# Hybrid attention and state-space layer on eight cores: the two gates' projections moved from the projection stage into the attention stage

## The chip, the cores and the metric

The kernel runs as one program on the 8 cores (two dies of four) of one Trainium2 chip. The metric is the device time in microseconds of the slowest core. TensorE does the matrix products, VectorE and ScalarE the element-wise work on what they leave in PSUM, GpSimd reads and writes SBUF alone, SyncE issues most DMAs. Each engine works its own queue in the order in which the program was written, and waits only where a semaphore is named.

## The reference, cut to what matters

```python
h = jnp.einsum('bld,df->blf', x, w_in)               # one projection, six parts
q, k, v, g_attn, u, g_ssm = jnp.split(h, ...)        # each 1024 columns
attn = attend(heads(q), k_h, v_h)                    # three dilated windows, 16 heads of 64, merged
y, s_re, s_im = s5_ssm(u, ...)                       # diagonal complex state space, a scan over positions
z = jax.nn.gelu(y)
z = z * jax.nn.sigmoid(z @ w_glu + b_glu)
branches = concatenate([attn * silu(g_attn), z * silu(g_ssm)], axis=-1)
out = layer_norm(DN_ALPHA * x + einsum('blf,fd->bld', branches, w_out) + b_out)
```

The two gates are g_attn and g_ssm: two products of x (2048 positions a core, 2048 inputs) with 1024 columns each, and silu. They are needed only where the branches are multiplied, after the attention and after the GLU. A short batch of sample tokens (16 a core) goes the same way.

## The kernel before

Each core has 2048 own positions (`TC`). The program is a row of blocks with a barrier of all engines between them (`run` and `run_block`): `ProjAll` with `Tables` and `BiasTable`; `ProjOwn` with `Ssm`; `Glu`; `Attn`; the attention of the sample tokens; the output projection with the layer norm. Inside a block several classes write their instructions for each engine as generators that yield a time, and `weave` always lets the one with the lowest time go on: those times set each engine's order, nothing else does.

`ProjOwn` works through a list of items (kind, chunk, r, ft). An item is 16 products of 128x128 weights with 512 positions, added up in one of two PSUM banks; at the end of each group stands a small one (kind `xq`, `xg`, ...) of 16 products with the 16 sample columns. q, k and v are copied out by ScalarE; for the gates (kinds `g` and `s`) ScalarE takes a tanh of half the bank and VectorE makes (tanh + 1) times the bank, which is twice the silu. The result goes to DRAM (`GT`, `GST`). There are 194 items; `rate` = 74 / 194 spreads them over the 72 units of `Ssm`, whose VectorE work is a chain: two multiplications out of PSUM, a sum, four scans, the carry.

`Attn` has 16 heads of 24 chunks. A chunk g is: `scores` (TensorE, 512 columns of keys x queries into a bank of scores), Exp (ScalarE), multiplication with the bias table (`times`, on VectorE; on GpSimd for every eighth chunk), `values` (TensorE, 512 columns, added to four banks of sums). TensorE issues scores(g) and then values(g - 3) (`LA` = 3); there are four banks of scores, and scores(g) waits for the Exp of chunk g - 4. When a head ends, ScalarE takes four Ln of the denominators (`logs`, one [64, 512] each) and one Exp of them all, VectorE copies the sums out (`leave`) and multiplies (`normalise`), GpSimd multiplies with the gate (`gate`), which was loaded from DRAM. The first two `values` of the next head wait for the Ln and the copies, since they overwrite those banks. The branch lies in SBUF (`brA`).

## Time and profile before

| | us |
|---|---|
| median of 3 runs (lowest to highest) | 2877.32 (2804.17 to 2881.78) |
| the profiled execution | 2799.42 |
| its span, slowest core (6) | 2797.8 |
| 0 to 852: ProjAll, Tables, BiasTable | 852 |
| 852 to 1617: ProjOwn with Ssm | 765 |
| 1617 to 1736: end of Ssm, Glu | 119 |
| 1736 to 2264: Attn | 528 |
| 2264 to 2512: sample attention | 248 |
| 2512 to 2798: output projection | 286 |

The stages are cut where the lines of the trace change. They follow one another on every engine, so the time is the sum of the stages. The profiled execution is 5 us below the lowest of the runs.

### The profile page before, as it was taken

Reading aid. Unit: us, or ns where it says so; the run is one execution under the profiler, and the core shown is the slowest. Engines: PE = TensorE matmul, PEld = TensorE weight load, DVE = VectorE, ACT = ScalarE, POOL = GpSimd, SP = SyncE. Lnnn points to the kernel's source line nnn. Section 1 sums busy time; section 2 is a strip of 40 time slices with the busy share of each in tenths; the row PEclk is TensorE's granted clock in tenths of the full one; section 3 lists DMA queues with packets and bytes.
Section 4 is the critical chain, followed back from the end, with each engine's and each line's share of the span. In section 5 each row is a group of like instructions: output and inputs, shape, how many; then the busy total and the mean of one; then the engine's idle time right before and its main releaser. Section 6 shows DMA issues by size and latency. Waiting matters only on the chain. (4 is left out here: it accounts for less than half of the span.)

```text
span 2797.8 us, 42731 instructions; the slowest of 8 cores (2763.7 to 2797.8 us)
## 1 busy us (share of the span) xinstructions
PE 2300.0 (82%) x14071; PEld 1168.8 (42%) x14071; DVE 1244.2 (44%) x2312; ACT 733.5 (26%) x1195; POOL 798.5 (29%) x1147
## 2 busy tenths in 40 slices
PE   5768999689996989999999937788888844659997
PEld 2323444334443445455545423444444434544442
DVE  0542545525401555354656526465555611115665
ACT  0112212354111112112112113555556511111111
POOL 1104778777721344100000000122222221111222
PEclk9888999899997999999999968555555555559998
DMA  9577763254924766555535343433332266643332
GB/s 157 101 128 156 167 135 100 71 109 116 194 56 125 189 139 179 156 133 133 118 87 137 84 108 105 124 87 99 107 85 86 49 118 184 173 136 108 136 136 79
DMA packets 343943, 341.93 MB, mean 122 GB/s; under 512 B 244096, under 2 KB 292272, under 8 KB 334320
## 3 DMA queue, kind: packets, MB, share of 16 engines
q1 hardware_dynamic: 326048, 231.91, 29.8%
q0 software_dynamic: 13072, 92.62, 18.1%
q10 hardware_dynamic: 4608, 14.68, 1.9%
q8 instruction: 117, 1.92, 0.3%
q14 instruction: 98, 0.80, 0.1%
HBM read 301.47 MB, written 113.35 MB: 148 GB/s over the span
## 5 line engine op out<-in xcount | busy, mean ns | idle before, releaser
L322 PE MATMUL ps<-big 128*128 128x512 bf16 (+2 forms) x6304 | 1311.9, 366 | 137.2 <-DMA big<-wft 39.9
L322 PEld LDWEIGHTS ps<-big 128*128 128x128 bf16 (+1 forms) x6304 | 575.6, 99 | 816.3 <-issue 203.7
L1006 POOL TENSOR_TENSOR big<-big 128x4 f32<-128x4 f32 (+6 forms) x768 | 338.2, 440 | 112.5 <-POOL big L1006 5.0
L455 ACT ACTIVATE big<-ps 128x512 bf16<-128x512 f32 (+1 forms) x200 | 171.5, 863 | 603.2 <-PE ps L322 446.1
L1806 DVE TENSOR_TENSOR big<-big 128x512 bf16<-128x512 bf16 x336 | 194.8, 594 | 231.4 <-ACT big L1776 228.8
L1776 ACT ACTIVATE big<-ps 128x512 bf16<-128x512 f32 x384 | 225.7, 597 | 218.1 <-PE ps L1740 165.8
L2120 PE MATMUL ps<-big 128*128 128x512 bf16 (+1 forms) x1088 | 249.3, 383 | 13.7 <-DMA big<-b_out 13.7
L1764 PE MATMUL ps<-big 128*128 128x128 bf16 (+1 forms) x832 | 155.0, 330 | 86.6 <-DVE big L1806 43.3
L1806 POOL TENSOR_TENSOR big<-big 128x512 bf16<-128x512 bf16 x48 | 61.8, 1288 | 463.4 <-ACT big L1776 463.4
L2120 PEld LDWEIGHTS ps<-big 128*128 128x128 bf16 (+1 forms) x1088 | 101.0, 98 | 144.0 <-issue 32.7
L636 POOL CAST big<-big 128x512 bf16<-128x512 f32 (+1 forms) x66 | 97.5, 1483 | 221.0 <-ACT big L596 209.0
L596 ACT ACTIVATE big<-ps 128x512 f32<-128x512 f32 (+2 forms) x130 | 63.4, 494 | 367.7 <-PE ps L322 291.6
L330 POOL DMA_DIRECT2D big<-wft x40 | 21.8, 546 | 433.7 <-PE ps L322 379.3
L1740 PE MATMUL ps<-big 64*128 64x256 bf16 x432 | 140.3, 408 | 0.0
L986 DVE CAST big<-ps 16x512 bf16<-16x512 f32 x16 | 10.9, 679 | 289.3 <-PE ps L802 289.3
L1764 PEld LDWEIGHTS ps<-big 128*128 128x128 bf16 x832 | 68.1, 126 | 165.7 <-issue 165.7
L1001 DVE TENSOR_TENSOR big<-big 128x1024 f32<-128x1024 f32 (+1 forms) x96 | 126.6, 1319 | 12.5 <-DVE big L970 5.5
L2177 POOL TENSOR_TENSOR big<-big 128x1024 f32<-128x1024 f32 (+1 forms) x17 | 57.6, 3387 | 207.3 <-DVE big L2152 207.3
L1293 DVE TENSOR_TENSOR_SCAN big<-big 128x128 f32<-128x128 f32 x256 | 107.6, 483 | 12.6 <-DVE big L1284 12.4
L1737 PE MATMUL ps<-big 64*128 64x128 bf16 x336 | 91.8, 311 | 13.1 <-DMA big<-QT 13.1
L1956 PE MATMUL ps<-big 128*128 128x128 f32 x224 | 54.4, 424 | 57.1 <-DMA big<-ck 57.1
L579 ACT ACTIVATE big<-ps 128x512 bf16<-128x512 f32 x64 | 38.2, 597 | 218.7 <-PE ps L322 215.6
(179 smaller groups left out, 2369.3 us busy)
## 6 DMA issues: line engine op xcount, KB each, us to landing
big<-xq POOLq DMA_DIRECT2D x15, 2048.0 KB, 19.1
big<-wft POOLq DMA_DIRECT2D x48, 512.0 KB, 7.9
UT<-big SPq DMA_DIRECT2D x128, 128.0 KB, 2.2
big<-UT SPq DMA_DIRECT2D x32, 512.0 KB, 7.6
big<-xr SPq DMA_DIRECT2D x16, 1024.0 KB, 6.2
y_o<-big POOLq DMA_DIRECT2D x16, 1024.0 KB, 4.6
VS<-big SPq DMA_DIRECT2D x64, 192.0 KB, 2.6
big<-VS SPq DMA_DIRECT2D x16, 768.0 KB, 7.7
```

The costliest lines, as they stand in the source:

```text
L322: inst = e.matmul(out, lhsT=lhsT, rhs=rhs, start=kt == 0, stop=kt == 15)
L455: e.activation(out=dst, in_=src, func=AF.Copy).then_inc(self.out["a"], 1)
L636: e.tensor_copy(out=dst, in_=src).then_inc(self.cast, 1)
L1001: self.c.step(self.k.nc.vector.tensor_tensor(out=out, in0=a, in1=b, op=MUL))
L1006: self.pc.step(self.k.nc.gpsimd.tensor_tensor(out=o, in0=a, in1=b, op=op))
L1293: e.tensor_tensor_scan(out=Q[:, x, 1:129], data0=k.rot[:, 0, g:g + 1].to_broadcast([128, 128]), data1=v[:, x, :], initial=self.carry[:, g: ...
L1737: e.matmul(self.part(out, d, 0, 1), lhsT=self.keys(h, d, sg, r), rhs=self.queries(h, d, sg, sg + 1, r), start=True, stop=True)
L1740: inst = e.matmul(self.part(out, d, 0, 2), lhsT=self.keys(h, d, sg, r), rhs=self.queries(h, d, sg, sg + 2, r), start=True, stop=True)
L1764: inst = e.matmul(self.sums(d, s0, s1, r, r % 4), lhsT=va, rhs=cols, start=d == 16 and kb >= 0 and r < 4, stop=True, skip_group_check=True)
L1776: e.activation(out=self.E[g % self.NE], in_=self.sb[g % len(self.sb)], func=AF.Exp, scale=SCALE).then_inc(self.e_done, 1)
L1806: e.tensor_tensor(out=self.P[g % self.NP].rearrange("p (j c) -> p j c", j=2), in0=self.E[g % self.NE].rearrange("p (j c) -> p j c", j=2), ...
L2120: e.matmul(ps[0:NT, :], lhsT=lhsT, rhs=wo3[:, ft, c], start=ft == 0, stop=False)
```

## The change

`ProjOwn` keeps k, v and q: 114 items, `rate` = 74 / 114. The 80 items of the gates go to a new class, `ProjGate`, which is woven with `Attn` into one block, and `Attn` now stands before `Glu`. x therefore stays in SBUF during the attention. `ProjGate` has one PSUM bank; `Attn` gives up one of its four banks of scores. A gate item starts every 5 chunks and is issued in four quarters of 4 products, one quarter a chunk; each product group of the next item waits until VectorE (or ScalarE, for the sample columns) has emptied the bank. In 24 chunks there are four full items and one of sample columns. In `Attn`, TensorE now issues values(g - 3) before scores(g), and with three banks scores need no wait of their own; the Ln of a finished head stand one Exp earlier, its last Exp stays where it was; VectorE's copies stand one multiplication earlier. The gate of attention is no longer stored and loaded; the branch is stored to DRAM (`BRA`, two heads at a time) and loaded whole (1024 x 2048 bf16, 4 MB) at the end of `Glu`.

```diff
...
+        M.top = x_end
+        gates = ProjGate(k, banks[7])
+        run(k, Attn(k, banks[0:3], banks[3:7], gates), gates)
         M.top = base
         k.brS = M.bf(8, TC)
+        k.brA = M.bf(8, TC)
         keep = M.top
         run(k, Glu(k))
-        M.top = keep
-        k.brA = M.bf(8, TC)
-        keep = M.top
-        run(k, Attn(k))
...
-        for kind in ("q", "g", "s"):
-            for ft in range(8):
-                items += [(kind, 3, r, ft) for r in range(4)] + [("x" + kind, 3, 0, ft)]
+        for ft in range(8):
+            items += [("q", 3, r, ft) for r in range(4)] + [("xq", 3, 0, ft)]
...
+        e.dma_start(out=k.brA, in_=k.BRA.rearrange("(f p) c -> p f c", p=128)).then_inc(self.bra_in, 16)
+        e.wait_ge(self.bra_in, 16)
...
+    def when(self, i):
+        j, m = divmod(i, 5)
+        return 24 * j + 5 * m + 0.5
...
+    def pe(self):
+        k, e = self.k, self.k.nc.tensor
+        for i, (kind, ft, r) in enumerate(self.items):
+            w = i // 5
+            for kt in range(16):
+                if kt % 4 == 0 and kind[0] != "x" or kt == 0:
+                    yield self.when(i) + kt // 4
+                if kt == 0:
+                    if i:
+                        self.done(e, i - 1)
+                    if i % 5 == 0:
+                        e.wait_ge(self.wt_in[w % 3], 16 * (w // 3 + 1))
+                rhs, out = (k.XTs3[:, kt, :], self.bank[:, 0:NS]) if kind[0] == "x" else (k.x[r][:, kt, :], self.bank)
+                inst = e.matmul(out, lhsT=self.wt[w % 3][:, kt, :], rhs=rhs, start=kt == 0, stop=kt == 15)
+            inst.then_inc(self.full, 1)
...
+            yield self.when(i) + (3.6 if kind[0] != "x" else 0.6)
...
+            e.activation(out=self.th[n % 2], in_=self.bank, func=AF.Tanh, scale=0.5).then_inc(self.th_done, 1)
...
+            yield self.when(i) + 4.1
...
+            e.scalar_tensor_tensor(out=dst, in0=self.th[n % 2], scalar=1.0, in1=self.bank, op0=ADD, op1=MUL).then_inc(self.out["d"], 1)
...
             yield g
+            if g >= self.LA:
+                self.values(e, (g - self.LA) // 24, (g - self.LA) % 24)
             if g < 24 * NH:
                 self.scores(e, g // 24, g % 24)
-            if g >= self.LA:
-                self.values(e, (g - self.LA) // 24, (g - self.LA) % 24)
...
-        if g >= n:
-            e.wait_ge(self.e_done, g - n + 1)
+        assert n == self.LA
...
             yield g + 1
+            if g % 24 == self.LA - 1 and g > 24:
+                self.logs(e, g // 24 - 1)
...
             if g % 24 == self.LA and g > 24:
-                self.logs(e, g // 24 - 1)
+                self.reciprocals(e, g // 24 - 1)
```

ScalarE's queue from the last chunks of one head into the next, before (L1776 is the Exp of a chunk, L1791 the Ln, L1793 the last Exp of a head):

```order
L1776 ACTIVATE big<-ps 128x512 x24
L1791 ACTIVATE big<-ps 64x512 x4
L1793 ACTIVATE big<-big 64x2048
L1776 ACTIVATE big<-ps 128x512 x24
L1791 ACTIVATE big<-ps 64x512 x4
```

And with the change (L1897 is the Exp of a chunk, L1912 the Ln, L1917 the last Exp of a head, L1691 the tanh of a gate, L1686 the copy of its sample columns):

```order
L1897 ACTIVATE big<-ps 128x512 x2
L1686 ACTIVATE big<-ps 128x16
L1897 ACTIVATE big<-ps 128x512 x5
L1912 ACTIVATE big<-ps 64x512 x4
L1897 ACTIVATE big<-ps 128x512 x2
L1917 ACTIVATE big<-big 64x2048
L1691 ACTIVATE big<-ps 128x512
L1897 ACTIVATE big<-ps 128x512 x5
```

The four Ln now stand two Exps earlier than the head's last Exp, and the first tanh of the new head stands right behind that Exp, ahead of the Exps of the next five chunks.

TensorE's queue at the same place, before (L1761 and L1764 are `values`, L1737 to L1740 `scores`):

```order
L1761 MATMUL ps<-big 128x4x16 x8
L1737 MATMUL ps<-big 128x128
L1738 MATMUL ps<-big 128x128
L1737 MATMUL ps<-big 128x128
L1738 MATMUL ps<-big 128x128
L1764 MATMUL ps<-big 128x128 x4
```

And with the change (L1880 and L1883 are `values`, L1856 and L1857 `scores`, L1676 the gates' projection):

```order
L1880 MATMUL ps<-big 128x4x16 x8
L1856 MATMUL ps<-big 128x128
L1857 MATMUL ps<-big 128x128
L1856 MATMUL ps<-big 128x128
L1857 MATMUL ps<-big 128x128
L1676 MATMUL ps<-big 128x512 x4
L1883 MATMUL ps<-big 128x128 x4
```

`values` now stand ahead of `scores`, and a quarter of a gate item (four products of 512 columns) stands behind the `scores` of four chunks in a row; then one chunk has none.

VectorE's queue there, with the change (L1930 is `times`, L1954 `leave`, L1962 `normalise`, L1709 what empties the gates' bank):

```order
L1930 TENSOR_TENSOR big<-big 128x512 x7
L1954 COPY big<-ps 64x512 x4
L1930 TENSOR_TENSOR big<-big 128x512
L1709 SCALAR_TENSOR_TENSOR big<-big,ps 128x512
L1930 TENSOR_TENSOR big<-big 128x512 x4
L1962 TENSOR_TENSOR big<-big 64x512 x4
L1709 SCALAR_TENSOR_TENSOR big<-big,ps 128x512
```

The operation that empties the gates' bank is new in this row of work; it waits for the tanh, and the multiplications of the next four chunks stand behind it.

## Rows read from the trace of the kernel before

**Rows 1.** Spans and granted clock of the cores and dies.

```profile
core 6: 2797.8 us, clock 0.811
...
die 0 (median of its cores): 2789.6 us, clock 0.812
die 1 (median of its cores): 2784.2 us, clock 0.814
```

**Rows 2.** Busy time by stage: PE, PEld, DVE, ACT, POOL, clock, DMA, GB/s.

```profile
852.00:1617.00 765.00, 703.23 (x4711) 372.10 (x4709) 387.92 (x863) 135.54 (x266) 110.97 (x98) 0.95 0.53 135
1617.00:1736.00 119.00, 67.99 (x372) 33.51 (x372) 53.80 (x96) 29.71 (x51) 0.53 (x1) 0.76 0.42 99
1736.00:2264.00 528.00, 421.41 (x3024) 219.53 (x3024) 287.11 (x464) 290.23 (x465) 128.76 (x64) 0.50 0.32 90
```

**Rows 3.** TensorE's groups, 852 to 1624 us.

```profile
L322 PE MATMUL ps<-big 128*128 128x512 bf16 x2555 | 588.4, 390 | 23.4 <-ACT big L596 12.4 <-DVE big L606 11.0
...
L322 PE MATMUL ps<-big 128*128 128x16 bf16 x512 | 17.7, 170 | 7.5 <-ACT big L596 6.4 <-DVE big L606 1.0
```

**Rows 4.** Timeline, ScalarE, end of the first stage: start, duration.

```profile
820.69 0.60 ACT L455 ACTIVATE big<-ps 128x512 bf16<-128x512 f32 x1 [2.86 <-PE ps L322]
824.15 0.60 ACT L455 ACTIVATE big<-ps 128x512 bf16<-128x512 f32 x1 [2.86 <-PE ps L322]
...
843.01 0.18 ACT L455 ACTIVATE big<-ps 128x16 bf16<-128x16 f32 x1 [0.22 <-PE ps L322]
843.42 0.18 ACT L455 ACTIVATE big<-ps 128x16 bf16<-128x16 f32 x1 [0.22 <-PE ps L322]
```

**Rows 5.** TensorE's waits, 852 to 1617 us.

```profile
PE ps L1205 <- DMA big<-UT: 20.2, 1, 20.2
PE ps L322 <- ACT big L596: 18.9, 7, 6.4
PE ps L322 <- DVE big L606: 12.0, 13, 3.7
```

**Rows 6.** VectorE's groups, 852 to 1624 us.

```profile
L1293 DVE TENSOR_TENSOR_SCAN big<-big 128x128 f32<-128x128 f32 x256 | 107.6, 483 | 12.6 <-DVE big L1284 12.4
...
L1278 DVE TENSOR_TENSOR big<-ps,big 128x512 bf16<-128x512 f32 x64 | 44.0, 687 | 113.3 <-PE ps L1205 113.3
L606 DVE SCALAR_TENSOR_TENSOR big<-big,ps 128x512 bf16<-128x512 bf16 x64 | 43.9, 686 | 104.6 <-ACT big L579 104.5
```

**Rows 7.** TensorE's waits in the attention.

```profile
PE ps L1764 <- DVE big L1806: 43.3, 15, 3.1
PE ps L1764 <- DVE big L1830: 33.1, 15, 2.2
```

**Rows 8.** Timeline of the attention, 1898 us on.

```profile
1898.75 0.61 PE L1740 MATMUL ps<-big 64*128 64x256 bf16 x2
1899.19 0.42 DVE L1806 TENSOR_TENSOR big<-big 128x512 bf16<-128x512 bf16 x1 [0.66 <-ACT big L1776]
...
1899.29 0.61 PE L1761 MATMUL ps<-big 128*128 128x32 bf16 x12
1899.51 0.60 ACT L1776 ACTIVATE big<-ps 128x512 bf16<-128x512 f32 x1 [0.48 <-PE ps L1740]
...
1899.83 0.60 PE L1740 MATMUL ps<-big 64*128 64x256 bf16 x2
```

**Rows 9.** Timeline, the end of a head.

```profile
1908.40 2.48 DVE L1830 COPY big<-ps 64x512 f32<-64x512 f32 x4
1908.91 2.05 ACT L1791 ACTIVATE big<-ps 64x512 f32<-64x512 f32 x4
...
1910.35 0.58 PE L1764 MATMUL ps<-big 128*128 128x128 bf16 x4 [2.21 <-DVE big L1830]
...
1911.06 1.91 ACT L1793 ACTIVATE big<-big 64x2048 f32<-64x2048 f32 x1
```

**Rows 10.** Timeline, GpSimd's gate multiplication.

```profile
1918.45 5.61 DVE L1806 TENSOR_TENSOR big<-big 128x512 bf16<-128x512 bf16 x5
...
1918.66 4.11 POOL L1846 TENSOR_TENSOR big<-big 64x2048 bf16<-64x2048 f32 x1 [1.29 <-DVE big L1838]
...
1923.20 0.59 PE L1764 MATMUL ps<-big 128*128 128x256 bf16 x2 [2.91 <-DVE big L1806]
```

**Rows 11.** Windows of single stretches, columns as in Rows 2.

```profile
2512.00:2515.40 3.40, 2.40 (x6) 0.87 (x7) 0.00 (x0) 0.00 (x0) 0.00 (x0) 0.50 1.01 424
2515.40:2518.80 3.40, 3.40 (x10) 1.21 (x9) 0.00 (x0) 0.00 (x0) 0.00 (x0) 0.54 0.88 371
2518.80:2530.00 11.20, 11.20 (x51) 4.52 (x50) 2.06 (x3) 0.00 (x0) 0.00 (x0) 1.00 0.00 1
...
1589.00:1609.00 20.00, 17.84 (x126) 9.38 (x124) 12.20 (x28) 2.47 (x6) 0.00 (x0) 1.00 0.07 27
...
1617.00:1628.00 11.00, 3.14 (x28) 2.90 (x28) 5.94 (x11) 3.61 (x7) 0.00 (x0) 0.67 0.12 48
```

**Rows 12.** ScalarE's groups in the attention.

```profile
L1776 ACT ACT_TABLE_LOAD x1 | 1.3, 1283 | 9.5 <-PE ps L1738 9.5
```

**Rows 13.** Timeline, ScalarE, from Exp (L832) to Sin (L833).

```profile
111.76 0.25 ACT L832 ACTIVATE big<-big 128x64 f32<-128x64 f32 x1
112.03 1.28 ACT L833 ACT_TABLE_LOAD   x1
```

**Rows 14.** DMA issues: count, KB each, median us to landing.

```profile
big<-xr SPq DMA_DIRECT2D x16, 1024.0 KB, 6.2
...
GST<-big SPq DMA_DIRECT2D x8, 512.0 KB, 4.7
...
big<-GST SPq DMA_DIRECT2D x4, 1024.0 KB, 7.1
```

More of the change, by code:

```diff
@@ L1612, in pool, with __init__, done, sp @@
         e.dma_start(out=self.J, in_=k.din["cj"][:, :]).then_inc(self.c_in, 16)
+class ProjGate:
+    def __init__(self, k, bank):
+        self.k, self.bank = k, bank
+        M, sem = k.M, k.sem
+        self.items = []
+        for ft in range(8):
+            for kind in ("g", "s"):
+                self.items += [(kind, ft, r) for r in range(4)] + [("x" + kind, ft, 0)]
+        self.wt = [M.bf(16, 128) for _ in range(3)]
+        self.GT = [M.bf(TC) for _ in range(2)]
+        self.stg = [M.bf(TC) for _ in range(2)]
+        self.th = [M.bf(512) for _ in range(2)]
+        self.wt_in = [sem("pg_wt_in%d" % i) for i in range(3)]
+        self.full, self.th_done = sem("pg_psum_full"), sem("pg_tanh")
+        self.out = {"a": sem("pg_act_emptied"), "d": sem("pg_dve_emptied")}
+        self.stg_out = [sem("pg_stg_out%d" % i) for i in range(2)]
+        self.attn = None
+    def when(self, i):
+        j, m = divmod(i, 5)
+        return 24 * j + 5 * m + 0.5
+    def done(self, e, i):
+        j, m = divmod(i, 5)
+        if m == 4:
+            e.wait_ge(self.out["a"], j + 1)
+        else:
+            e.wait_ge(self.out["d"], 4 * j + m + 1)
+    def sp(self):
+        k, e = self.k, self.k.nc.sync
+        for i, (kind, ft, r) in enumerate(self.items):
+            if kind == "s" and r == 3:
+                yield self.when(i) + 6
+                self.done(e, i)
+                e.dma_start(out=k.GST[ft * 128:(ft + 1) * 128, :], in_=self.stg[ft % 2]).then_inc(self.stg_out[ft % 2], 16)
+        for b in range(2):
+            e.wait_ge(self.stg_out[b], 16 * 4)
+    def pe(self):
+        k, e = self.k, self.k.nc.tensor
+        for i, (kind, ft, r) in enumerate(self.items):
+            w = i // 5
[10 more added lines that the diff above has]
+            inst.then_inc(self.full, 1)
+    def act(self):
+        k, e = self.k, self.k.nc.scalar
+        n = 0
+        for i, (kind, ft, r) in enumerate(self.items):
+            yield self.when(i) + (3.6 if kind[0] != "x" else 0.6)
+            if kind[0] == "x":
+                e.wait_ge(self.full, i + 1)
+                e.activation(out=k.HS3[:, {"xg": 24, "xs": 40}[kind] + ft, :], in_=self.bank[:, 0:NS], func=AF.Copy).then_inc(self.out["a"], 1)
+                continue
+            if n >= 2:
+                e.wait_ge(self.out["d"], n - 1)
+            e.wait_ge(self.full, i + 1)
+            e.activation(out=self.th[n % 2], in_=self.bank, func=AF.Tanh, scale=0.5).then_inc(self.th_done, 1)
+            n += 1
+    def dve(self):
+        k, e = self.k, self.k.nc.vector
+        n = 0
+        for i, (kind, ft, r) in enumerate(self.items):
+            if kind[0] == "x":
+                continue
+            yield self.when(i) + 4.1
+            if r == 0 and ft >= 2:
+                if kind == "g":
+                    e.wait_ge(self.attn.gated, 2 * (ft - 1))
+                else:
+                    e.wait_ge(self.stg_out[ft % 2], 16 * (ft // 2))
+            dst = (self.GT if kind == "g" else self.stg)[ft % 2][:, 512 * r:512 * r + 512]
+            e.wait_ge(self.th_done, n + 1)
+            e.scalar_tensor_tensor(out=dst, in0=self.th[n % 2], scalar=1.0, in1=self.bank, op0=ADD, op1=MUL).then_inc(self.out["d"], 1)
+            n += 1
+    def pool(self):
+        k, e = self.k, self.k.nc.gpsimd
+        for w in range(16):
+            yield 24 * (w - 2) - 1 if w >= 3 else -1
+            if w >= 3:
+                e.wait_ge(self.full, 5 * (w - 2))
+            r0 = ({0: 16, 1: 32}[w % 2] + w // 2) * 128
+            e.dma_start(out=self.wt[w % 3], in_=k.din["wft"][r0:r0 + 128, :].rearrange("p (k f) -> p k f", k=16)).then_inc(self.wt_in[w % 3], 16)
@@ L1615, with __init__ @@
 class Attn:
-    def __init__(self, k):
-        self.k = k
+    def __init__(self, k, scores, sums, gates):
+        self.k, self.gates = k, gates
+        gates.attn = self
         M, sem = k.M, k.sem
@@ L1624, in __init__ @@
         self.QT = [M.bf(TC) for _ in range(2)]
-        self.GT = [M.bf(TC) for _ in range(2)]
+        self.br = [M.bf(TC) for _ in range(2)]
         self.VA = {16: M.bf(32, 192), 4: M.bf(20, 192), 1: M.bf(17, 192)}
@@ L1633, in __init__ @@
         self.n, self.t = M.f32(4, 512), M.f32(4, 512)
-        self.sb, self.acc = k.banks[0:4], k.banks[4:8]
+        self.sb, self.acc = scores, sums
         groups = [(2, 16, 0, r) for r in range(16)]
@@ L1640, in __init__ @@
         self.kq_in = [sem("att_kq_in%d" % i) for i in range(2)]
-        self.g_in = [sem("att_g_in%d" % i) for i in range(2)]
+        self.br_out = [sem("att_br_out%d" % i) for i in range(2)]
         self.b_in = [sem("att_bias_in%d" % i) for i in range(2)]
@@ L1667, in sp @@
             e.dma_start(out=self.bias[b], in_=k.BT[:, 1536 * hp:1536 * hp + 1536].rearrange("p (h x c) -> p h x c", h=2, x=3)).then_inc(self.b_in[b], 16)
-            e.dma_start(out=self.GT[b], in_=k.GT[rows, :]).then_inc(self.g_in[b], 16)
+            if hp >= 2:
+                self.store(e, hp - 2)
             for x, d in enumerate((16, 4, 1)):
@@ L1681, in sp, with store @@
                         e.dma_start(out=va[:, d * (sg + 1):d * (sg + 2), :], in_=src).then_inc(self.v_in[d], 16)
+        for hp in (6, 7):
+            yield 48 * (hp + 1) + 14
+            self.store(e, hp)
+        for b in range(2):
+            e.wait_ge(self.br_out[b], 16 * 4)
+    def store(self, e, hp):
+        e.wait_ge(self.gated, 2 * (hp + 1))
+        e.dma_start(out=self.k.BRA[128 * hp:128 * hp + 128, :], in_=self.br[hp % 2]).then_inc(self.br_out[hp % 2], 16)
     def keys(self, h, d, sg, r):
```

19 lines of the change are left out of this document (12 added, 7 removed).

## The prediction

> **What bounds the kernel now.** I began with the cores [rows 1]: core 6 ends last with 2797.8 us, the dies lie 5 us apart, so core 6 speaks for all. Then busy time by stage [rows 2]. The stages follow one another, so a microsecond counts where its own stage ends last. In the projection stage TensorE is busy 703 of 765 us at a granted clock of 0.95, near the higher level of 2.4 GHz, and VectorE 388: TensorE is the bound. In the attention TensorE is busy 421 of 528 us, but at a clock of 0.50, the level of 1.2 GHz, for the whole stage. That is the opening for this change: TensorE there spends its time at half speed, and ScalarE and VectorE are each busy 55% of it.
>
> Next the timeline inside the attention [rows 8]: a chunk takes 1.08 us, 0.54 for `scores` and 0.54 for `values`. 512 columns at 1.2 GHz are 0.43 us, so each of the two has a gap of 0.11 behind it. Twice a head TensorE stands still: 2.2 us at the end of a head, for the copies [rows 7, 9], and 2.9 us while GpSimd's gate multiplication runs and VectorE's multiplications take 5.6 us instead of some 2 [rows 7, 10]. 24 x 1.1 + 2.2 + 2.9 = 31.6 us a head, and 16 heads are 506 us of the 528; the rest is the first load and the last head's end.
>
> **What the change removes: the gates in the projection stage.** An item of 16 products of 512 columns takes 3.45 us at 2.4 GHz, one of 16 columns 0.41 [rows 4]. 64 of the one and 16 of the other, 1024 of the stage's 2592 large products (2555 are in the trace) and half of its 512 small ones [rows 3]: 221.0 + 6.5 = 227.5 us, all on the engine that bounds the stage. The 12.0 us in which TensorE waited for L606 go too [rows 5], but I leave them out, since other waits should grow.
>
> What is late next? Per eight rounds of nine units: of TensorE's 703 us there stay 703 - 227 = 476, or 59.5 us a round; of VectorE's 388 us there go the 43.9 of L606 [rows 6], which leaves 344, or 43 a round, and some 5 of waits between operations that depend on each other (12.6 of them at L1293, [rows 6]). TensorE stays the bound on average. In the two units of a round that make y, though, VectorE has twice the work, and the product item that used to hide its chain (2.6 items a unit, now 1.6) is shorter. The end of the stage shows that chain bare: TensorE busy 3.1 of 11 us, clock 0.67 [rows 11]. I bound this cost by 0 and by 5 us a round, 40 in all, and take 15, nearer to 0 because the bound has 11 us of slack a round. **Saved: 212 us.**
>
> **What it adds: the same products in the attention.** First the clock. At the start of the output projection TensorE works at 0.50 with no gap from 2513 on, and from 2518.8 on it has 1.00 [rows 11]. In the mixed stretch 1589 to 1609 it is busy 17.8 of 20 us, among small products, and keeps 1.00. In a chunk with a gate quarter TensorE would have 1024 + 4 x 512 = 3072 columns to do: at 1.2 GHz 2.56 us of 2.8, four such chunks in a row. It would be as dense as in the stretch that brought 1.00 about, so I expect 2.4 GHz in the gate chunks.
>
> A head then, at 2.4 GHz. `values` and `scores` 0.43 us, a quarter 4 x 0.216 = 0.86 [rows 4], and a gap of 0.11 to 0.22 from [rows 8]; it is not shown at 2.4 GHz, so I take 1.45 us. 16 such chunks: 23.2. The four chunks that end an item have no quarter: 0.6 each, since ScalarE needs 0.60 for an Exp and TensorE 0.55. Behind them the next item waits for the one bank: tanh 0.60 [as the Exp in rows 8], L1709 0.69 as L606 [rows 6], 0.1 of hand-over, less the two chunks' `values` and `scores` that run meanwhile: 0.3. Together 3.6. Four chunks without any item, 2.4, and the sample columns' product and its copy, 0.3. Sum 29.5.
>
> The end of a head. ScalarE's queue is now: Ln x4, two Exps, the Exp of 2048, tanh. From the moment at which the last `values` end, with 1.3 for a table load, the four Ln end at 1.9, 2.5, 3.0, 3.4 (0.5 apart: four take 2.05 in [rows 9]). TensorE has `scores` and a quarter to do, 1.25, then waits until 2.5 for the second Ln: 1.25 of idle time. The two Exps end at 4.5, the long one (1.91, [rows 9]) at 6.3, a second table load at 7.6, tanh at 8.2, L1709 at 9.0. TensorE reaches the first quarter of the next item at 5.2 and stands until 9.0: 3.85. All chunks are queued behind it. So 5.1 us, against 2.2 now.
>
> The table loads: a function's table costs 1.28 us when it isn't there [rows 12, 13]; Exp and Ln need one load for the whole attention [rows 12], while Exp to Sin costs one [rows 13]. For tanh among Exp and Ln the trace shows nothing: 0 to 2 loads a head. By that rule it is two loads a head, 2.6 us; by the pair's row in the trace alone none, and the sum would be 41 us lower.
>
> GpSimd's gate multiplication (4.1 us) still holds VectorE's up. TensorE runs three chunks ahead of `values`, now 3 x 1.45 = 4.35 us instead of 3.2, which covers one more microsecond; but L1709, for which the next item waits, may stand behind a held multiplication. Bounds 0 and 4.1, taken 2.0, a little under today's 2.9.
>
> Clock lost after the stops: behind a stop of 3.85 us I expect 1.2 GHz for a while, as in [rows 11], where 2513 to 2518.8, 5.8 us, ran at half speed; that costs half of it, 2.9. For the GpSimd stop a part of that again. Bounds 0 and 6, taken 3.5.
>
> Sum 29.5 + 5.1 + 2.0 + 3.5 = 40.1 us a head against 31.6: +8.5, times 16 = +136, less 4 for the first head, which has no end of a head before it: **+132 us.** ScalarE's work is 24 x 0.6 + 4.0 + 2.4 + 2.6 = 23.4 us a head and VectorE's some 21 (their 290 and 287 us by 16 heads [rows 2], and the gates'), so neither is the bound.
>
> **What it moves.** Loading `brA`: 4 MB, issued when two of GLU's five steps are left, some 18 us before its end; 1 MB lands in 6.2 to 7.1 us [rows 14], so 4 MB in up to 28, of which 0 to 10 us stick out; 3. The last store of the branch, 0.5 MB at 4.7 us and less [rows 14], and ScalarE's load in the last head: 2. The stores of `GT` and `GST` move or vanish, and weights of 1 MB each come in two windows ahead at a DMA share of 0.32: nothing. The barriers are the same in number. **+5.**
>
> **Sum:** 2799.4 - 227.5 + 15 + 132 + 5 = **2724 us**, -2.7%. This stands against the profiled execution, 2799.42 us, the low end of the runs shown; their median, 2877.32, is 2.8% above it, and a median of the changed kernel with the same spread would be as far above 2724. 2% (56 us) is about what a measurement of this kernel can tell from no change.
>
> **Rivals.**
> *Cheap ends of heads.* No table loads and no lost clock: 40.1 - 2.6 - 3.5 = 34.0 a head, +36 us in all, time 2628. For it: Exp and Ln share a table, and 17.8 of 20 us busy held the clock [rows 11]. Against it: the stop of 3.85 is mostly the long Exp, and it stays.
> *The gain is eaten by waits.* VectorE's order holds the gates' bank behind a blocked multiplication (4.1 instead of 2.0), 6 us of clock per head instead of 3.5, coupling of 40 in the projection stage: 44.7 a head, +206; 2799 - 227 + 40 + 206 + 8 = 2826; halfway to it from the forecast lies 2775. No difference to be told. For it: [rows 10], and the one bank of the gates.
> *The clock swings.* The Trainium skill (TensorE: Matmul & The Clock Gate, A second HAM failure mode: psum-queue depth-cycling) tells of a kernel that goes through PSUM banks with small idle gaps and swings between the two levels. As a mechanism of this kernel, from rows: gate chunks at 1.2 GHz take 2.8 us instead of 1.45. Half of them so: 40.1 - 3.5 + 8 x 1.35 = 47.4 a head, +249, time 2841. All of them, the clock never rising: 16 x 2.8 + 8 x 1.1 + 5 = 58.6 a head, +428, time 3020, **slower by 8%**. It becomes slower than 2% at 48.3 us a head, when 54% of the gate chunks run at 1.2 GHz. For it: the attention holds 0.50 for 528 us though TensorE is busy 80% of it [rows 2]. Against it: the columns a chunk treble.
> *That it doesn't do what it says*, with the gates not in the attention's gaps, is excluded by the order of TensorE's queue.
>
> **How the numbers follow.** Forecast 0.50 (2680 to 2770), of which 0.42 below 2743, the bound of 2%. Cheap ends 0.15. Gain eaten 0.20, all within 2%. Swinging clock 0.15: 0.06 within, 0.09 slower. Faster 0.57, same 0.34, slower 0.09. The range takes in half of the cheap ends and the gain eaten in full: 2630 to 2850.
>
> **What the profile of the changed kernel would show.** The projection stage 553 us (538 to 593), TensorE still busy over 85%. The attention 660 us (565 to 735), a clock between 0.8 and 1.0 in the gate chunks, 32 table loads of 1.28 us, TensorE's longest wait at L1676 for L1709, some 4 us a head. The gates' load shows as SyncE's wait at the end of GLU. I am wrong if the attention's clock stays at 0.5, or if the projection stage falls by much less than 200 us, which would mean VectorE's chain bounds it.

## The result, and the profile after

The changed kernel takes 2786.16 us (median of nine runs, 2778.63 to 2848.58) against 2806.80 us for the kernel before (nine runs). The ratio is 0.9941, with a 95% interval of 0.9917 to 0.9965: 0.6% faster, no difference by the 2% bound. I had forecast 2724 us, 2.7% faster. This ratio and the one of the best kernel below leave out the executions in which one die ran at a lower granted clock, so they are not the quotients of the medians beside them.

Stage by stage, as the median over the eight cores. The attention runs from its first product of scores to its last gate multiplication, the projection stage from its first L1205 product to the last z:

```
                       before   after   change   forecast
up to the projections   888.2   888.8     +0.6        0
projection stage        737.7   520.2   -217.5     -212
attention               517.1   713.9   +196.8     +132
all the rest            641.4   643.3     +1.9       +5
span                   2784.2  2771.2    -13.0      -75
```

Each line is a median of its own, so the lines do not add up exactly to the span. The projection stage gave what was forecast, and the attention took 65 us more than forecast. So nearly the whole error lies in one stage. First the cores of the changed kernel, answering to [rows 1]:

```profile
core 3: 2794.2 us, clock 0.861
core 4: 2784.8 us, clock 0.862
...
die 0 (median of its cores): 2772.9 us, clock 0.864
die 1 (median of its cores): 2771.2 us, clock 0.864
```

Core 3, the slowest, came to the projection stage 33 us later than the median core; its attention is as long as the others' (713 us). I read core 4. Busy time by stage on core 4 of the changed kernel (columns as in [rows 2]; projection stage, then attention):

```profile
896.00:1421.00 525.00, 464.79 (x3420) 264.61 (x3418) 366.33 (x807) 96.43 (x190) 99.59 (x76) 0.92 0.63 155
...
1440.00:2154.00 714.00, 574.79 (x4304) 289.63 (x4304) 293.50 (x528) 369.75 (x576) 129.30 (x77) 0.86 0.31 81
```

TensorE keeps the projection stage at 465 of 525 us, 89%, where I had foreseen 476. In the attention the granted clock has risen from 0.50 to 0.86, as hoped, but not to 1.0. The clock's records of this kernel show two levels only, 0.50 and 1.00, so 0.86 is 28% of the stage, some 200 us, at 1.2 GHz.

TensorE's waits in the attention of the changed kernel, core 4 (total, times, longest; [rows 7] of before):

```profile
PE ps L1676 <- DVE big L1709: 62.3, 63, 3.4
PE ps L1883 <- DVE big L1930: 28.8, 15, 2.3
...
PE ps L1883 <- DVE big L1954: 12.0, 8, 1.6
PE ps L1883 <- ACT big L1912: 11.2, 7, 1.7
```

And the table loads on ScalarE in the same stage ([rows 12] had one):

```profile
L1912 ACT ACT_TABLE_LOAD x16 | 20.5, 1283 | 9.9 <-PE ps L1880 9.9
L1691 ACT ACT_TABLE_LOAD x15 | 19.2, 1283 | 0.3
```

Now one end of a head in the changed kernel's timeline (core 4; start, duration, engine, line, operation, idle time before it and its releaser):

```profile
1791.84 1.04 PE L1676 MATMUL ps<-big 128*128 128x512 bf16 x4
...
1793.43 1.04 PE L1676 MATMUL ps<-big 128*128 128x512 bf16 x4
...
1794.84 1.28 ACT L1912 ACT_TABLE_LOAD   x1 [0.31 <-PE ps L1880]
...
1796.13 2.04 ACT L1912 ACTIVATE big<-ps 64x512 f32<-64x512 f32 x4
1797.56 0.38 PE L1883 MATMUL ps<-big 128*128 128x128 bf16 x4 [1.49 <-ACT big L1912]
...
1799.31 1.91 ACT L1917 ACTIVATE big<-big 64x2048 f32<-64x2048 f32 x1
...
1801.23 1.28 ACT L1691 ACT_TABLE_LOAD   x1
1802.53 0.60 ACT L1691 ACTIVATE big<-ps 128x512 bf16<-128x512 f32 x1
...
1803.83 1.09 DVE L1930 TENSOR_TENSOR big<-big 128x512 bf16<-128x512 bf16 x3
...
1804.06 1.87 PE L1676 MATMUL ps<-big 128*128 128x512 bf16 x4 [3.41 <-DVE big L1709]
...
1806.86 1.89 PE L1676 MATMUL ps<-big 128*128 128x512 bf16 x4
...
1810.38 0.39 PE L1883 MATMUL ps<-big 128*128 128x128 bf16 x4
...
1811.04 1.04 PE L1676 MATMUL ps<-big 128*128 128x512 bf16 x4
...
1811.91 0.39 PE L1883 MATMUL ps<-big 128*128 128x128 bf16 x4
1812.15 4.06 POOL L1972 TENSOR_TENSOR big<-big 64x2048 bf16<-64x2048 f32 x1 [0.33 <-POOL big L1930]
...
1812.57 0.40 PE L1883 MATMUL ps<-big 128*128 128x128 bf16 x4
...
1813.47 3.69 DVE L1930 TENSOR_TENSOR big<-big 128x512 bf16<-128x512 bf16 x3
...
1816.64 0.59 PE L1883 MATMUL ps<-big 128*128 128x128 bf16 x3 [1.91 <-DVE big L1930]
...
1817.70 1.89 PE L1676 MATMUL ps<-big 128*128 128x512 bf16 x4
...
1819.38 0.63 PE L1883 MATMUL ps<-big 128*128 128x256 bf16 x2
...
1822.18 0.63 PE L1883 MATMUL ps<-big 128*128 128x128 bf16 x3
```

The reader should follow the quarter of a gate item, L1676. Where its four products take 1.04 us TensorE has 2.4 GHz, where they take 1.89 it has 1.2. Both stops that I had forecast are there, near the lengths forecast: 1.49 and 3.41 us at the end of the head (1.25 and 3.85 forecast), 1.91 us behind GpSimd's multiplication (2.0 forecast). After the 3.41 the quarters take 1.87 and 1.89, after the 1.91 again 1.89. A chunk with a quarter is 1.53 us long at the high level (1810.38 to 1811.91) and 2.80 at the low one (1819.38 to 1822.18); one whose `scores` are four small products instead of two or three takes 1.59 (1791.84 to 1793.43). The windows of the same stretch show two cold stretches, 6.8 us each; the first begins while TensorE still stands in the 3.41 us stop (columns as in [rows 2]):

```profile
1802.30:1809.10 6.80, 5.04 (x20) 2.31 (x20) 2.91 (x7) 2.38 (x5) 0.00 (x0) 0.50 0.42 166
1809.10:1816.00 6.90, 5.23 (x37) 2.64 (x36) 4.84 (x5) 2.99 (x5) 5.09 (x2) 0.99 0.00 0
1816.00:1822.80 6.80, 6.16 (x22) 2.27 (x23) 2.01 (x5) 1.19 (x2) 0.21 (x1) 0.50 0.19 77
```

### The profile page after: what moved, and what is told of

The parts are those of the page before. It is cut to its first block and busy times, and to the rows that moved or that the text cites. A ratio compares the mean times of both kernels' runs of the same rounds, so it can differ in the third digit from the quotient of the medians.

```text
span 2794.2 us, 42330 instructions; the slowest of 8 cores (2754.2 to 2794.2 us)
## 1 busy us (share of the span) xinstructions
PE 2224.7 (80%) x14071; PEld 1134.9 (41%) x14071; DVE 1230.3 (44%) x2312; ACT 773.5 (28%) x1226; POOL 786.4 (28%) x1147
## 5 line engine op out<-in xcount | busy, mean ns | idle before, releaser
L324 PE MATMUL ps<-big 128*128 128x512 bf16 (+1 forms) x5024 | 1083.4, 374 | 130.2 <-DMA big<-wft 48.9
L324 PEld LDWEIGHTS ps<-big 128*128 128x128 bf16 x5024 | 469.0, 100 | 685.8 <-issue 193.6
L1676 PE MATMUL ps<-big 128*128 128x512 bf16 (+1 forms) x1280 | 322.3, 382 | 62.2 <-DVE big L1709 62.2
L1007 POOL TENSOR_TENSOR big<-big 128x4 f32<-128x4 f32 (+6 forms) x768 | 315.7, 411 | 112.5 <-POOL big L1007 5.0
L1897 ACT ACTIVATE big<-ps 128x512 bf16<-128x512 f32 x384 | 226.0, 597 | 303.8 <-PE ps L1859 186.3
L1930 DVE TENSOR_TENSOR big<-big 128x512 bf16<-128x512 bf16 x336 | 174.4, 542 | 250.8 <-ACT big L1897 216.1
L2246 PE MATMUL ps<-big 128*128 128x512 bf16 (+1 forms) x1088 | 248.4, 382 | 14.3 <-DMA big<-b_out 14.3
L1930 POOL TENSOR_TENSOR big<-big 128x512 bf16<-128x512 bf16 x48 | 56.5, 1177 | 489.7 <-ACT big L1897 489.7
L1676 PEld LDWEIGHTS ps<-big 128*128 128x128 bf16 x1280 | 94.5, 103 | 187.2 <-issue 132.5
L597 ACT ACTIVATE big<-ps 128x512 f32<-128x512 f32 (+3 forms) x114 | 60.9, 538 | 385.9 <-PE ps L324 326.9
L1883 PE MATMUL ps<-big 128*128 128x128 bf16 (+1 forms) x832 | 116.3, 262 | 58.7 <-DVE big L1930 29.1
L2246 PEld LDWEIGHTS ps<-big 128*128 128x128 bf16 (+1 forms) x1088 | 100.8, 98 | 143.8 <-issue 32.1
L1883 PEld LDWEIGHTS ps<-big 128*128 128x128 bf16 x832 | 73.1, 111 | 139.7 <-issue 108.2
L1709 DVE SCALAR_TENSOR_TENSOR big<-big,ps 128x512 bf16<-128x512 bf16 x64 | 44.0, 688 | 172.5 <-ACT big L1691 172.5
L698 DVE TENSOR_TENSOR big<-big 128x64 f32<-128x64 f32 (+4 forms) x248 | 89.1, 359 | 32.6 <-ACT big L835 4.3
```

The costliest lines, as they stand in the source:

```text
L324: inst = e.matmul(out, lhsT=lhsT, rhs=rhs, start=kt == 0, stop=kt == 15)
L698: self.c.step(self.k.nc.vector.tensor_tensor(out=o, in0=a, in1=b, op=op))
L1007: self.pc.step(self.k.nc.gpsimd.tensor_tensor(out=o, in0=a, in1=b, op=op))
L1676: inst = e.matmul(out, lhsT=self.wt[w % 3][:, kt, :], rhs=rhs, start=kt == 0, stop=kt == 15)
L1883: inst = e.matmul(self.sums(d, s0, s1, r, r % 4), lhsT=va, rhs=cols, start=d == 16 and kb >= 0 and r < 4, stop=True, skip_group_check=True)
L1897: e.activation(out=self.E[g % self.NE], in_=self.sb[g % len(self.sb)], func=AF.Exp, scale=SCALE).then_inc(self.e_done, 1)
```

## The experiments

The theory: each stop costs its own length and a stretch at 1.2 GHz behind it, and there are two such pairs a head. The rival: the clock only goes along with the waits, or the new order of chunks itself and the products of every chunk make the loss. Eleven kernels in three groups, each group on one chip beside a run of the kernel before (2811.85, 2818.42 and 2811.71 us); a twelfth, timed, repeats the best.

"Cold" below is the time in the attention at 1.2 GHz from the clock's records, "waits" the idle time of TensorE in the attention in gaps over 0.15 us, "period" the mean distance between two ends of heads, all medians over the cores, and "time" the profiled execution's.

```
                      attention   cold   waits   period   time     next to
before                  517.1      517      84    31.4    2799.42
after                   713.9      210     127    43.6    2796.19
order_alone             528.9      529      90    32.2    2822.13   before
tanh_first              673.3      130     113    40.8    2759.27   after
exp_for_tanh            651.2      112     101    39.4    2736.88   after
dve_gate                649.7      110     104    39.3    2738.22   after
filler                  703.6      137     101    42.8    2785.84   after
filler_dve_gate         622.9       40      65    37.5    2704.03   dve_gate
shift                   667.2      125     111    40.6    2758.21   after
shift_dve_gate          664.1      166      95    40.5    2747.53   dve_gate
recip_dve               794.2      269     201      -     2868.60   after
recip_dve_gate          741.3      249     166      -     2844.07   dve_gate
tanh_first_dve_gate     609.1       67      78    36.6    2697.85   both parts
```

The projection stage lay between 517 and 527 us in all kernels derived from the changed one, so what follows is told by the attention alone. (Some expectations name 716 us and a growth of 199 for the 713.9 and 196.8 of the table; no bound below hangs on the difference.)

One thing can be read from the table as a whole. In the changed kernel 587 us of attention are left when the waits are taken off. In its eight variants that keep the Ln they are 519 to 569 us (with 180 x 0.216 = 39 us taken off as well for the work thrown away, where there is any). Were the waits the whole loss, it would be 587 in all of them. Against the changed kernel the rest falls by 0.32 to 0.42 us for each microsecond less of cold time.

**The order alone.** The kernel before, with three banks of scores, `values` ahead of `scores`, and the Ln and the copies moved as in the change; the gates stay in the projection stage.

```diff
-        self.sb, self.acc = k.banks[0:4], k.banks[4:8]
+        self.sb, self.acc = k.banks[0:3], k.banks[4:8]
...
-            if g < 24 * NH:
-                self.scores(e, g // 24, g % 24)
             if g >= self.LA:
                 self.values(e, (g - self.LA) // 24, (g - self.LA) % 24)
+            if g < 24 * NH:
+                self.scores(e, g // 24, g % 24)
...
```

Expected: 

> The kernel before with only the attention's new order: three banks of scores, values ahead of scores, the Ln one Exp and VectorE's copies one multiplication earlier; the gates stay in the projection stage. From the first scores to the last gate multiplication a core of before takes 517 us (median of the cores). Theory (the chunk's order costs nothing, what was lost in the changed kernel is stops at the two places of a head and the clock behind them): 510 to 525 us, the other stages as before. Rival (three banks and the new order are themselves a part of the 199 us by which the attention grew): 530 us or more.

Measured: attention 528.9 us, 11.8 more than before. That is above the theory's 525 and just short of the rival's 530: the lost bank and the order are not free, they cost 0.8 us a head. The other 185 of the 196.8 us come with the gates.

**The long Exp behind the first tanh.** ScalarE does the tanh first, so TensorE gets the gates' bank 1.9 us sooner.

```diff
             if g % 24 == self.LA and g > 24:
+                yield g + 1.2
                 self.reciprocals(e, g // 24 - 1)
```

Expected: 

> The changed kernel, only that a head's long Exp (1.91 us) stands behind the first tanh of the next head instead of ahead of it. Attention of the changed kernel: 716 us (median of the cores). Theory (TensorE's stop of 3.4 us behind L1709 is the long Exp and the table load, and a shorter stop costs less clock too): 1.9 x 15 = 29 us less for the stop and 0 to 25 for the clock, 662 to 687 us. Rival (the time only moves to another wait of the same head end): 705 us or more.

Measured: attention 673.3 us, 40.6 less, as the theory has it. 1.9 us sooner at 15 ends of heads is 28 us. Not all of it is kept, for the stop behind GpSimd grows (core 4, where the changed kernel had 62.3 and 28.8 us):

```profile
PE ps L1676 <- DVE big L1709: 40.0, 59, 1.8
PE ps L1883 <- DVE big L1931: 34.7, 15, 2.7
```

All the waits together fell by 14 us. The other 27 go with the 80 us less of cold time.

**The table loads.** In this kernel the gates' tanh is replaced by an Exp, so the gates' values are others; it prices the loads and nothing else.

```diff
-            e.activation(out=self.th[n % 2], in_=self.bank, func=AF.Tanh, scale=0.5).then_inc(self.th_done, 1)
+            e.activation(out=self.th[n % 2], in_=self.bank, func=AF.Exp, scale=0.5).then_inc(self.th_done, 1)
```

Expected: 

> The changed kernel with Exp in the place of the gates' tanh, so that the gates' values are others; it prices the 31 table loads. Theory (both loads of a head lie on TensorE's path): no loads but the first, 2.6 x 15 = 39 us less and 0 to 25 for the clock, 652 to 677 us. Rival (ScalarE's loads are hidden, since it is busy half of the time): 705 us or more.

Measured: 651.2 us, 62.7 less, a little below the theory's range. One load is left in the whole attention. 31 loads of 1.28 us are 40 us of ScalarE, which was busy 370 of 714 us and is not the bound; leaving them out still gives 62.7 us of time, more than their own length: 26 us less of waits, and 98 us less cold.

**The gate multiplication on VectorE.** GpSimd's L1972 (4.06 us, in which VectorE's three multiplications take 3.69) becomes one operation of 2.28 us on VectorE, three chunks later than the normalisation.

```diff
     def dve(self):
...
+            if g % 24 == self.LA + 6 and g > 24:
+                self.gate(e, g // 24 - 1)
...
     def pool(self):
...
-            if g % 24 == 8 and g > 24:
-
-                e.wait_ge(self.p_done["p"], (g + 1) // 8)
-                self.gate(e, g // 24 - 1)
-                e.wait_ge(self.gated, g // 24)
```

Expected: 

> The changed kernel with the multiplication by the gate on VectorE (three chunks after the normalising) instead of GpSimd. Theory (GpSimd's 4.1 us hold VectorE's multiplications up, TensorE stops 1.9 us for it and then works at half the clock for one to two stretches of 3.4 us): 1.9 x 15 = 29 us less for the stop, 15 to 40 for the clock, 645 to 675 us. Rival (VectorE's own 2.2 us in the same queue hold the bank of the gates up as long): 700 us or more.

Measured: 649.7 us, 64.2 less: 4.0 a head for a stop that was 1.91 long. This is the plainest sign of the theory. The stop's waits were 28.8 us, and all waits together fell by 22; the larger part goes with 100 us less of cold time. The records of the clock have one cold stretch a head now, not two. The operation on its new engine, core 4 of this kernel:

```profile
1809.94 2.28 DVE L1975 TENSOR_TENSOR big<-big 64x2048 bf16<-64x2048 f32 x1
```

**Work thrown away.** Into the 3.41 us stop, and into nothing else, go twelve products whose result is overwritten.

```diff
+                    if w and i % 5 == 1:
+                        at = self.attn
+                        e.wait_ge(at.e_done, 24 * w + 4)
+                        for f in range(12):
+                            e.matmul(at.sb[(24 * w + 6) % 3], lhsT=self.wt[w % 3][:, f, :], rhs=k.x[r][:, f, :], start=True, stop=True)
                     if i:
                         self.done(e, i - 1)
```

Expected: 

> The changed kernel with twelve more products of 128x512 for TensorE, thrown away, in the 3.4 us for which it waits for the tanh behind the table load at each end of a head: no wait is taken away, the engine is only kept busy in it. The theory (the attention lost more than forecast because each stop takes TensorE to 1.2 GHz for about 6.8 us, and a cold stretch costs its half): the cold stretch behind the end of the head goes, cold time in the attention falls from 205 us to 90 to 140, and the attention from 714 us to 665 to 695, a gain of 1.5 to 3 us a head for work that is thrown away. The rival (the waits alone make the loss, and the clock only follows them): 714 us or more, as the filler can only add to what is on TensorE.

Measured: 703.6 us, 10.3 less, where I had said 19 to 49. The timeline of this kernel at an end of a head (core 4) shows why:

```profile
1777.57 2.76 PE L1675 MATMUL ps<-big 128*128 128x512 bf16 x12
1778.22 1.28 ACT L1696 ACT_TABLE_LOAD   x1
...
1781.05 1.02 PE L1681 MATMUL ps<-big 128*128 128x512 bf16 x4 [0.71 <-DVE big L1714]
...
1787.67 4.06 POOL L1977 TENSOR_TENSOR big<-big 64x2048 bf16<-64x2048 f32 x1 [0.69 <-DVE big L1967]
...
1788.17 4.51 DVE L1935 TENSOR_TENSOR big<-big 128x512 bf16<-128x512 bf16 x3
...
1792.16 0.58 PE L1888 MATMUL ps<-big 128*128 128x128 bf16 x3 [2.74 <-DVE big L1935]
...
1793.22 1.89 PE L1681 MATMUL ps<-big 128*128 128x512 bf16 x4
```

The first quarter behind the end of the head now takes 1.02 instead of 1.87 us: the cold stretch is gone here, and the engine was only kept busy for it. Cold time fell to 137 us, as expected; the time did not follow. The faster chunks run into GpSimd's multiplication further ahead, and that stop grew from 1.91 to 2.74 us and, over the stage, from 28.8 to 39.9 us. That is where most of the gain went. So the price of the clock had to be measured without that stop:

Expected: 

> The twelve thrown-away products in the 3.4 us stop, now together with the gate multiplication on VectorE. In the filler's own run half of what the clock gave back went into a longer stop behind GpSimd (2.74 for 1.91 us); that stop is not here. Beside the run with the gate multiplication on VectorE alone (attention 650 us, cold 110 us) nothing differs but the products in a stop that is there anyway. Theory: cold time 110 to under 50 us, and each us of it gone brings 0.4 to 0.5 us: attention 615 to 630. Rival (the stops make the loss, the clock only follows them): 645 or more.

The edits are the two above together. Measured: 622.9 us, against 649.7 with the gate multiplication on VectorE alone: 26.8 us gained by 180 products more. The window over the whole attention, core 4, first without and then with them (columns as in [rows 2]):

```profile
1426.00:2075.00 649.00, 521.52 (x4238) 281.69 (x4300) 293.00 (x544) 369.68 (x576) 64.42 (x61) 0.92 0.35 89
```

```profile
1447.00:2068.00 621.00, 536.70 (x4420) 289.05 (x4484) 301.56 (x544) 369.76 (x576) 69.93 (x61) 0.97 0.35 93
```

TensorE is busy 15 us longer and the stage ends 27 us earlier. Cold time fell from 110 to 40 us, so a microsecond less at the low level brought 0.38 us. The waits fell by 39 us, which is what the thrown-away products fill, so the gain is not in them. That settles it between the theory and the first rival: the clock has a price of its own. For the changed kernel, 210 us of it are 80 us.

**One number: when the items begin.** Every item begins two chunks earlier, so that no tanh stands between the Ln and the long Exp.

```diff
-        return 24 * j + 5 * m + 0.5
+        return 24 * j + 5 * m - 1.5
```

Expected: 

> The changed kernel with one number changed: every item of the gates' projection begins two chunks earlier (24j + 5m - 1.5 for + 0.5), so that no item's tanh falls to ScalarE between the Ln, the long Exp and the next table load; nothing is taken away, the loads stay at 31 or 32. Theory (a stop costs itself and a cold stretch behind it): TensorE's longest wait for the emptying of the gates' bank falls from 3.4 us to under 1 us, attention 714 to 655 to 690. Rival (the loads and the logarithms cost ScalarE the same wherever they stand, the wait only moves to the scores' Exp): 700 or more.

Measured: 667.2 us, 46.7 less, inside the range, but by another way than I said. The longest wait for the gates' bank fell to 1.9 us, not under 1, and the waits for the head's Ln and copies grew:

```profile
PE ps L1676 <- DVE big L1709: 35.5, 33, 1.9
PE ps L1883 <- DVE big L1954: 25.8, 9, 3.0
PE ps L1883 <- DVE big L1930: 24.2, 17, 2.5
PE ps L1883 <- ACT big L1912: 17.0, 6, 2.9
```

Expected of the shift with the gate multiplication on VectorE: 

> The same shift with the gate multiplication on VectorE. The long Exp behind the first tanh and the gate multiplication on VectorE together came to an attention of 609 us with a wait of 1.9 us for the bank and 67 us cold. If the shift takes the whole stop and the last cold stretch: 570 to 600 us, cold under 40. If the shift only moves the stop to the scores' Exp: 609 or more.

Measured: 664.1 us, no better than the shift alone, and 14 us worse than the gate multiplication on VectorE alone; I had expected 570 to 600. The waits are not the reason, they are 95 us against 104. The bank's wait was 1.8 us and the Ln's and copies' still up to 3.0; but cold time rose to 166 us. Two windows of this kernel, core 4, side by side (columns as in [rows 2]):

```profile
1794.50:1801.30 6.80, 6.36 (x75) 3.35 (x72) 2.12 (x6) 3.93 (x8) 1.75 (x2) 0.98 0.01 2
1801.30:1808.10 6.80, 6.46 (x41) 3.07 (x40) 1.65 (x4) 2.23 (x4) 1.14 (x1) 0.51 0.42 77
```

TensorE was busy 6.36 of 6.8 us, with no wait over 0.5 us, and had the low level next. What it had in that stretch was 75 products, most of them the chunks without a quarter and the sample columns' item of 16. So a stop is not the only thing after which the clock falls. Why it does so here and not in the other kernels, which run the same chunks in another order, stays open.

**No logarithm.** The denominators' reciprocal on VectorE straight from the banks of sums, the numerators' copies on ScalarE, no Ln, no long Exp and no table load.

```diff
-            if g % 24 == self.LA and g > 24:
-                self.reciprocals(e, g // 24 - 1)
...
-            e.activation(out=self.t[num, q, :], in_=self.acc[q][den, :], func=AF.Ln).then_inc(self.ln, 1)
+            e.activation(out=self.n[num, q, :], in_=self.acc[q][num, :], func=AF.Copy).then_inc(self.ln, 1)
...
-            e.tensor_copy(out=self.n[num, q, :], in_=self.acc[q][num, :]).then_inc(self.num, 1)
+            e.reciprocal(out=self.t[num, q, :], in_=self.acc[q][den, :]).then_inc(self.num, 1)
...
```

Expected: 

> The changed kernel with the denominators' reciprocal on VectorE, straight from the banks of sums, and the numerators' copies on ScalarE: no Ln, no long Exp and no table load is left in the attention. Each end of a head gives ScalarE 4.5 us back (2 loads of 1.28 and the Exp of 1.91). The theory (the end of a head costs its stop and the cold stretch behind it): attention 620 to 655 us and the 3.4 us wait for the emptying of the gates' bank gone, if a reciprocal of 64x512 takes VectorE under 1 us; if it takes 2 us or more, VectorE has the end of the head and it is 680 us or more. The rival (the attention is bound by the products and waits of every chunk): 700 us or more.

Expected of the same with the gate multiplication on VectorE: 

> Both: the reciprocals on VectorE, and the gate multiplication on VectorE three chunks after the normalisation, so that GpSimd no longer holds VectorE for 4.1 us. If the two stops each brought a cold stretch of their own, none is left: cold time under 40 us, attention 560 to 600 us (per head 16 chunks of 1.51, 4 of about 2.1 and 4 of about 1.1, 37 at most). If the clock falls for another reason than these stops (the density of small products), cold time stays over 80 us and the attention at 620 us or more.

Measured: 794.2 and 741.3 us. The condition in the first expectation decided it. The group of the reciprocals and the wait of TensorE behind them, core 4 of the first:

```profile
L1952 DVE RECIPROCAL big<-ps 64x512 f32<-64x512 f32 x54 | 175.4, 3306 | 1.2 <-PE ps L1880 0.8
```

```profile
PE ps L1883 <- DVE big L1952: 117.9, 26, 5.6
```

A reciprocal of 512 columns takes 3.31 us, where the copy of the same bank takes 0.62 (2.48 for four, [rows 9]), and the long way round over Ln, a long Exp and two table loads is the cheaper one. The new waits put these two kernels on the rivals' side of both bounds, but for this reason; they do not tell the theory from its rivals.

**Both stops at once.** The long Exp behind the first tanh, and the gate multiplication on VectorE; the two edits stand above.

Expected: 

> The changed kernel with the long Exp behind the first tanh, and the gate multiplication on VectorE; the table loads stay (31). Alone the two gave 40.6 and 64.2 us of attention. If they act on two separate stops, the sum holds: 714 - 105 = 609 us, 600 to 625. If both only keep the clock up in the same stretch, it is 640 us or more.

Measured: 609.1 us, 104.8 less than the changed kernel, where the two apart gave 40.6 and 64.2, together 104.8. The two stops and their stretches are separate and add up. The same kernel, timed:

Expected: 

> The long Exp behind the first tanh and the gate multiplication on VectorE, timed in five rounds against the kernel before. One look gave 2698 beside 2818 us. Theory (the two stops and the cold stretch behind each were what ate the gain of the changed kernel, which stands at 0.994): ratio 0.955 to 0.965. Rival (the one look was lucky, or the shorter attention is given back by transfers around it): 0.975 or more.

Measured: 2690.20 us (median of seven runs) against 2817.65, **ratio 0.9536, 95% interval 0.9509 to 0.9563**, slightly better than the 0.955 to 0.965 expected. It beats the kernel before by 4.6%, and the changed one, which stands at 0.994. The window of its attention, core 4 (columns as in [rows 2]):

```profile
1420.00:2029.00 609.00, 521.99 (x4304) 277.64 (x4304) 295.24 (x544) 369.65 (x576) 65.59 (x61) 0.94 0.37 95
```

## Why the prediction was right or wrong

The forecast's direction was right and its size was not: 75 us of gain became 13 of span. By its own steps:

- *Projection stage, -227.5 + 15.* Right: -217.5 against -212. TensorE's busy time fell by 225 us (from 688 to 463, medians over the cores). Its 12.0 us of waits for L606 went, others grew, and all waits together rose by 5. So the chain of VectorE cost a little less than the 15 that I had taken between 0 and 40.
- *Moves, +5.* Small as forecast: +1.9 with all the small changes of the other stages.
- *The clock rises in the gate chunks.* Right in kind: 0.50 became 0.86.
- *Stops.* Right in place and near in size: 1.49 and 3.41 us shown for 1.25 and 3.85, 1.91 shown for 2.0. The three shorter waits for the bank sum to (62.3 - 15 x 3.41) / 16 = 0.7 us a head, where the sum had four of 0.3. All of TensorE's waits between two ends of heads are 7.8 us in the trace, and 5.1 + 2.0 + 1.2 = 8.3 in the sum.
- *Two table loads a head.* Right: 31 loads and one more for the first Exp, 32 in all.
- *"Sum 29.5 + 5.1 + 2.0 + 3.5 = 40.1 us a head": this is the step that failed.* Measured is a period of 43.6 us, against 31.4 before. Two of its terms were too small:
  - **The chunks, 29.5 with the four bank waits, so 28.3 without.** 43.6 less 7.8 of waits and 4.6 for the clock (next item) are 31.2, which is 2.9 more. The two kernels with little cold time between the ends of heads agree with this: filler_dve_gate and tanh_first_dve_gate, without their waits, their cold time's price and what is thrown away, leave about 31. In rows: the sum took 1.45 for each of the 16 chunks with a quarter, but nine take 1.53 and the seven with four small `scores` products 1.59, which is 1.7 more; the eight chunks without a quarter took 0.66 for 0.6 (two `values`, 1811.91 and 1812.57 in the timeline above), which is 0.5 more. The last 0.7 I have not located.
  - **The clock, 3.5, which measured 4.6.** Between two ends of heads 12.2 us are cold, and a microsecond of it costs 0.38 (from the runs with the thrown-away products; 0.32 to 0.42 over all variants gives 3.9 to 5.1). I had granted the 3.41 us stop a full cold stretch of 5.8 us at half its length, and the GpSimd stop "a part of that again". The trace has two stretches a head, most often of 6.8 us (3.4 to 10.2), alike behind a stop of 3.41 and one of 1.91 us. That the cost came out no further off is in part luck: the cold time was sized at about 7 us and was 12.2, and its price at 0.5 and was 0.38. By the chunks alone, 2.80 for 1.53, the price would be 0.45; a part of each cold stretch lies in the stop itself, where it costs nothing.

  Together 2.9 + 1.1 - 0.5 = 3.5. So the stops and the clock, which the experiments are about, say why the attention is dear and how to make it cheaper; of what the forecast missed they are the smaller part. The second rival above, the products of every chunk, has the larger.
- *The first head.* I had counted 4 us off for it. From the first product to the first Ln it takes 48.7 us against 35.7, which is 13.0 more, not 4.5. In it 16.6 us are at 1.2 GHz, from the start of the stage on and behind the wait of 8.5 us for the first values. At 0.38 that is 6 us, for which the sum had no term. With 15 x 12.25 = 183.7 for the rest this is the whole +196.8. The forecast's 15 x 8.5 + 4.5 = 132 is 65 short: 56 in the periods (3.5 a head in the changed kernel, and 0.2 because the period before is 31.4 and not 31.6) and 8.5 here.
- *The rivals.* "The gain is eaten by waits" came nearest: 44.7 us a head. But it came near by luck. Its longer GpSimd stop (4.1) was 1.9, its 6 us of clock 4.6, and its 40 us of coupling in the projection stage 10; the chunks' own pace, which it left at 29.5, filled the gap. The swinging clock was held for a case apart, half of the quarter chunks at 1.2 GHz. The clock did swing, at 28% of the stage, and so belonged into the sum. The Trainium skill (TensorE: Matmul & The Clock Gate, A second HAM failure mode: psum-queue depth-cycling) tells of such swings in a kernel with frequent small idle gaps and of a throughput lost between bursts. The trace agrees as to the swing, with 210 us cold; the runs add that most of it went with two stops of 3.4 and 1.9 us, since with these shortened or gone 67 us are left.

## What to carry to other kernels

When work is moved to where TensorE comes up to 2.4 GHz, price each stop there above its length: taking away a stop of 1.9 us was worth 4.0 us a head, making one of 3.4 us shorter by 1.9 was worth 2.7, and twelve products a head thrown away in it made the stage 27 us shorter. So look for the stops before adding the work, and take away the causes (a table load, a long operation in front of a short one that is waited for, a GpSimd operation beside VectorE's), even on engines that are busy half the time. And when a term is multiplied by 16 in every head, measure it for each of its forms: 0.08 to 0.14 us too little for a chunk was here more of the error than the clock. When no row at the new level shows it, give it a range in the sum.

## What the hardware showed

- A reciprocal of 64x512 in fp32 on VectorE from the banks took 3.31 us, five times the copy of the same shape.
- The gate multiplication of 64x2048 takes 4.06 us on GpSimd and 2.28 on VectorE. While GpSimd runs it, three of VectorE's multiplications take 3.69 to 4.51 us instead of 1.09 (1803.83 in the timeline above).
- The granted clock fell after stops of 3.4 and of 1.9 us, for 3.4 to 10.2 us, most often 6.8, and in one variant also after a stretch in which TensorE was busy 6.36 of 6.8 us with short products.
